# A decoder layer on eight cores: the first attention stage, the pooling stage and the first scores laid out anew

### What is the reference?

```python
xn = rms_norm(h, norm_mix_g)                 # x * rsqrt(mean(x*x) + eps) * g
proj = xn @ w_in                             # (B, S, 5120): u_pool 512 | q | k | v, 1536 each
y_pool = pool_mixer(u_pool, pool_w, pool_scale)
#   for windows w = 2, 4, 8, 16, on 128 channels each:
#   pooled = (trailing sum of w tokens of u) / min(pos + 1, w) - u
#   y_pool = (pooled @ pool_w[group]) * pool_scale
y_attn = dilated_mixture_attention(q, k, v)  # three groups of 4 heads, dilations 1, 4, 16, window 128*dilation
h = h + concat[y_pool, y_attn] @ w_out
h = h + (silu(rms_norm(h) @ w_gate) * (rms_norm(h) @ w_up)) @ w_down     # D_FF = 5632
h = h + sigmoid(rms_norm(h) @ w_pg) * (p @ w_pp)
y = rms_norm(h)
```

### What was edited?

- x: four buffers instead of three for the first four tiles (the fourth lies in two ring slots), with a new order of the x and weight transfers. The first pair's tiles are turned ahead of the first projection, with four banks for the turns of the first stage instead of two, and from the second pair on the tiles are taken in the order 2, 3, 0, 1.
- The norm vector for all partitions is no longer read as 128 rows (1 MB): one row is read, multiplied by a row of ones on TensorE (GS) and copied to `gba` by VectorE. The identity comes in on SyncE's queue and is cast by VectorE. The small constants and the bias tables come later.
- The first V2 projections start chunk by chunk in banks of their own (VS), and V2 and K2 steps of the second pair stand among those of the first.
- U: the matmul writes its bank in the order in which uT needs it, and ScalarE copies a bank in one instruction instead of four. The M matmul is split in four that write in the order wanted, and ScalarE copies it in two instructions instead of four.
- The windows of 8 and 16 tokens are summed by a running sum (`tensor_tensor_scan`, one instruction) instead of three or four additions; windows 2 and 4 stay as they were.
- U, M and UH have fixed banks. The mix blocks of the first half, some first scores and the mixed products of the W stage have new planned times and a new order.

```diff
+PAIR1 = 7 * FILL + 1.4
+
+
+def order_of(z):
+
+    p, i = divmod(z, 4)
+    return p, (i if p == 0 else (2, 3, 0, 1)[i])
+
+
+def number_of(p, q):
+
+    return 4 * p + (q if p == 0 else (2, 3, 0, 1)[q])
+
+
+def xbuf(z):
+    return z if z < 4 else (z - 1) % 3
+
+
+def xprev(z):
+    return z - (4 if z < 7 else 3)
+
+
 def norm_source(z):
 
-    p, q = divmod(z, 4)
-    base = 10 * FILL * p
-    return base + (20 - 10 * FILL, 27 - 10 * FILL, 2, 8)[q]
+    p, i = divmod(z, 4)
+    if p == 0:
+        return (-17.0, -15.0, -8.0, -4.2)[i]
+    if p == 1:
+        return (8.6, 16.0, PAIR1 + 9.0, PAIR1 + 4.2 * FILL)[i]
+    return PAIR1 + 10 * FILL * (p - 1) + (20 - 10 * FILL, 27 - 10 * FILL, 2, 8)[i]
...
+    at(34, "NBA")
+    for n in range(4):
+        at(-58 + 0.1 * n, "GS", n)
+        at(-57 + 0.1 * n, "E", ("GS", n))
     for z in range(32):
         tau = norm_source(z)
-        at(norm_source(z - 3) - 1.8 if z >= 3 else -50 + z, "X", z)
-        at(tau - 7.5, "SQ", z)
-        at(tau - 5.5, "RS", z)
-        at(tau - 4.8, "NM", z)
+        at(norm_source(xprev(z)) - 1.8 if z >= 4 else -50 + z, "X", z)
+        square = (-24, -20.5, -13.5, -9.5)[z] if z < 4 else tau - 7.5
...
         for hf in range(2):
             at(tau + 0.5 * hf, "TR", z, hf)
             at(tau + 0.5 * hf + 0.6, "E", ("TR", z, hf))
-            if z % 4 < 2:
+            if order_of(z)[1] < 2:
                 at(tau + 0.5 * hf + 0.61, "TAIL", z, hf)
+    for q in range(4):
+        for kk in range(3):
+            at((-1.8 if q == 3 else max((-13.4, -13.3, -6.8)[q], -13.4 + 4 * kk)) + 0.1 * q + 0.1 * kk, "VS", q, kk)
     t = 0
+    for q in range(4):
+        t = fill(t, FILL / 4, "V2", 0, q)
+    for h in range(4):
+        for half in range(2):
...
+            t = fill(t, FILL / 2, "K2", 0, half, h)
+        if h in (1, 2):
+            t = fill(t + 0.7, FILL, "V2", 1, h + 1)
+    for h in range(4):
+        t = fill(t, FILL / 2, "Q2", 0, h)
     for p in range(8):
 
-        halves = ((0, 1, 2, 3), ()) if p == 0 else ((0, 1), (2, 3))
-        for half in range(2):
-            for q in halves[half]:
+        if p == 1:
+            for h in range(4):
+                t = fill(t, FILL / 2, "K2", p, 1, h)
+        if p > 1:
+            for q in (2, 3):
                 t = fill(t, FILL, "V2", p, q)
             for h in range(4):
-                t = fill(t, FILL / 2, "K2", p, half, h)
-        for h in range(4):
-            t = fill(t, FILL / 2, "Q2", p, h)
+                t = fill(t, FILL / 2, "K2", p, 1, h)
+        if p > 0:
+            for q in (0, 1):
+                t = fill(t, FILL, "V2", p, q)
+            for h in range(4):
+                t = fill(t, FILL / 2, "K2", p, 0, h)
+            for h in range(4):
+                t = fill(t, FILL / 2, "Q2", p, h)
         for i in range(0, 8, 2):
             q, h = divmod(i, 4)
             items(t + 1.0 + 3.2 * i, [(2, p, q, h), (2, p, q, h + 1)])
...
+    seg.append(("U", t, t + 7.8 * FILL))
     for n in range(len(seg) - 1):
         key, a, b = seg[n]
         if key[1] < 0:
...
         at(a, "NB", key[0], key[1])
         at(a2 - 2.0, "NBS", key[0], key[1])
         for i in range(0, 16, 2):
-            items(a2 + 1.0 + (b2 - a2) * i / 16, [(key[0], key[1], i), (key[0], key[1], i + 1)])
+            first = 1.8 if seg[n + 1][0][0] in (0, "U") and seg[n + 1][0][1:] != (-1,) else 1.0
+            items(a2 + first + (b2 - a2) * i / 16, [(key[0], key[1], i), (key[0], key[1], i + 1)])
     last_items = seg[-1][2]
     start = t
     for c in (3, 2, 1, 0):
...
-            tm = tp + 0.75 * (c + 2) + 0.6
+            tm = tp + 0.75 * (c + 2) + (2.6 if c == 1 else 0.6)
             at(tm, "M", c, n)
             at(tm + 0.4, "E", ("M", c, n))
             if n == 3:
                 at(tm + 1.5, "MO", c)
+    turns = [-7.4, -3.95, 2.0, 8.3, 10.9, 14.3, 17.8, 21.2]
+    scales = [-17.0, -12.0, -7.0, -3.0, 7.0] + [x - 4.4 for x in turns[5:]]
...
-        mix_block(0, b, t - 20 + 4.2 * b)
+        turn, scale = turns[b], scales[b]
+        mix_block(0, b, t + (scale - 8.5 if b < 3 else turns[b - 3] + 0.5), t + scale - 2.2, turn - scale + 2.2)
     return t
 
 
...
-    for g in range(2):
-        for m in DOWNS:
+    for m in DOWNS:
+        for g in range(2):
             T = fill(T, SIXTEEN, "Z", t, "w", s, g, m)
...
     k = step[0]
+    if k == "VS":
+        return [("V", 2, step[2])]
     if k == "V2":
-        return [("V", 2, kk) for kk in range(4)]
+        return [("V", 2, kk) for kk in range(3 if step[1] == 0 else 0, 4)]
     if k == "K2":
         return [("K", 2, step[3])]
...
         k = s[0]
-        if k in ("V2", "K2", "Q2", "V", "K", "Q", "U", "UH", "M"):
+        if k == "GS":
+            where = ((5, 6, 7, 2)[s[1]], 0, 512)
+        elif k == "VS" and s[2] == 0:
+            where = ((0, 1, 2, 5)[s[1]], 0, 512)
+            PLACE[("V2", 0, s[1])] = where
+        elif k == "VS" or k == "V2" and s[1] == 0:
+            held = [(s, x[1]) if x[0] == ("VS", s[1] if k == "VS" else s[2], 0) and k == "V2" else x for x in held]
+            continue
+        elif k == "M":
+            where = (s[2] % 3 if s[1] == 0 else 0, 0, 512)
+        elif k == "UH":
+            where = (0, 0, 512)
+        elif k == "U":
+            where = (2 - s[2] % 2, 0, 512)
+        elif k in ("V2", "K2", "Q2", "V", "K", "Q"):
             where = (ring_a % 3, 0, 512)
             ring_a += 1
         elif k == "TR":
-            where = (3 + ring_t % 2, 0, 512)
+            where = ((3, 4, 6, 7)[ring_t % 4] if s[1] < 4 else 3 + ring_t % 2, 0, 512)
...
-        return s[1] % 4 < 2 or s[2] == 0
+        return s[2] == 0 or order_of(s[1])[1] < 2 and s[1] > 1
     if k == "T":
         return False
...
-        xb = [sb(f"xb{i}", [128, D], F32, R + 8192 * i) for i in range(3)]
+        xb = [sb(f"xb{i}", [128, D], F32, R + 8192 * i if i < 3 else RING + 8 * 4096) for i in range(4)]
         gba = sb("gba", [128, D], F32, R + 24 * K1)
         xn = [sb(f"xn{i}", [128, D], BF16, R + 32 * K1 + 4096 * i) for i in range(2)]
...
-                begun = step[0] == "W" and ("WA",) + step[1:] in STARTED
+                begun = step[0] == "W" and ("WA",) + step[1:] in STARTED or step[:2] == ("V2", 0)
                 if not begun:
                     free(step)
...
+                    pe.wait_ge(gba_in, 0)
+                    pe.wait_ge(ones_set, 0)
+                    nc.tensor.matmul(psum(s), ones[0:1, :], grow[0:1, 512 * n:512 * n + 512], start=True, stop=True
+                                     ).then_inc(filled.sem, filled.tick(s))
+                elif k == "VS":
+                    _, q, kk = s
+                    if kk == 0:
+                        free(s)
+                    for hf in range(2):
+                        pe.wait_ge(copied(("TR", q, hf)), ("TR", q, hf))
+                    have(("V", 2, kk))
+                    for j in range(4):
+                        k_ = 4 * kk + j
+                        lhs = H[:, k_, q * 128:(q + 1) * 128] if q < 2 else xa[:, k_, (q - 2) * 128:(q - 1) * 128]
+                        nc.tensor.matmul(psum(("V2", 0, q)), lhs, slots_n[SLOT[("V", 2, kk)]][:, j, :],
+                                         start=(kk == 0 and j == 0), stop=False)
+                elif k == "TR":
                     _, z, hf = s
                     free(s)
+                    pe.wait_ge(ident_made, 0)
                     pe.wait_ge(normed, z)
...
-                    nc.tensor.matmul(psum(s), poolw[:, c, :], pooled[pool_no(c, n) % 4][:], start=True, stop=True
-                                     ).then_inc(filled.sem, filled.tick(s))
+                    for m in range(4):
+                        cols = slice(128 * m, 128 * m + 128)
+                        inst = nc.tensor.matmul(psum(s)[:, cols].rearrange("p (r b l) -> p l b r", r=4, b=4), poolw[:, c, :],
+                                                pooled[pool_no(c, n) % 4][:, cols].rearrange("p (l b r) -> p l b r", b=4, r=4),
+                                                start=True, stop=True)
...
-                view = uT[c % 2][:, 16:2064].rearrange("p (n m l b r) -> p r b l m n", n=4, m=4, l=8, b=4, r=4)
-                for b in range(4):
-                    inst = put(view[:, r, b], src[:, b * 128:(b + 1) * 128].rearrange("p (l m n) -> p l m n", l=8, m=4))
-                inst.then_inc(done.sem, done.tick(s))
+                view = uT[c % 2][:, 16:2064].rearrange("p (n m x r) -> p r x m n", n=4, m=4, x=32, r=4)
+                put(view[:, r], src.rearrange("p (x m n) -> p x m n", x=32, m=4)
+                    ).then_inc(done.sem, done.tick(s))
             elif k == "M":
                 _, c, n = s
...
-                    sv = src[:, m * 128:(m + 1) * 128].rearrange("p (l b r) -> p r b l", l=8, b=4)
-                    if m < 2:
-                        dst = hn[:, c, 4 * m + n, :]
-                    else:
-                        dst = mo[c % 2][:, 4 * (m - 2) + n, :]
```

(128 more changed lines are left out.)

6 lines of the change are left out of this document (1 added, 5 removed).

### Where does the old version spend its time?

The page is one execution under the profiler, slowest core; times in us unless marked ns, Lnnn a source line. Parts: engine busy times, 40 slices in busy tenths (PEclk is TensorE's granted clock), DMA queues, the critical chain, the costliest instruction groups (busy, mean ns, idle before and its releaser), DMA issues.

```text
span 3047.6 us, 44298 instructions; the slowest of 8 cores (3034.3 to 3047.6 us)
## 1 busy us (share of the span) xinstructions
PE 2945.6 (97%) x18368; PEld 1731.3 (57%) x18368; DVE 1667.8 (55%) x2819; ACT 968.3 (32%) x1924; POOL 199.2 (7%) x378
## 2 busy tenths in 40 slices
PE   5999999999979999999999999989999999999998
PEld 3777755555437448448458444464476475484443
DVE  2454312213565657567667553856666576575545
ACT  3555313323442421221221242505212212212424
POOL 1000000000000000000001010000000000001000
PEclk9999999999999999999999999999999999999999
DMA  9333332222154454554654645764544445546442
GB/s 217 111 108 119 69 71 42 42 51 47 25 171 91 84 88 86 90 83 77 103 85 83 113 90 117 203 163 80 88 84 85 93 73 97 89 85 112 90 97 111
DMA packets 102808, 290.25 MB, mean 95 GB/s; under 512 B 35536, under 2 KB 39248, under 8 KB 95568
## 3 DMA queue, kind: packets, MB, share of 16 engines
q0 software_dynamic: 54368, 196.27, 36.8%
q1 hardware_dynamic: 41712, 83.61, 8.5%
q10 hardware_dynamic: 6528, 7.54, 0.8%
HBM read 459.31 MB, written 24.31 MB: 159 GB/s over the span
## 4 chain that ended last, share of the span: by engine, by line
PE 67%; ACT 3%; DVE 2%; issue 1%; DMA 1%; ACTq 0%; POOL 0%; DVEq 0%
PE bank L1048 33%; PE bank L1089 14%; PE bank L807 12%; PE bank L845 3%; PE bank L788 3%; ACT xnb L1315 1%; PE bank L983 1%; PE bank L1112 1%; DMA ring<-wo 1%; ACT hn L1254 1%; DMA recf<-rec_d 0%; DVE ff L1541 0%; ACT hn L1245 0%; DVE Tp L1809 0%; PE bank L975 0%
## 5 line engine op out<-in xcount | busy, mean ns | idle before, releaser
L788 PE MATMUL bank<-xa,ring 128*128 128x512 bf16 (+1 forms) x2304 | 409.0, 334 | 5.5 <-ACT uT L1219 3.8
L807 PE MATMUL bank<-ring,hn 128*128 128x512 bf16 x1536 | 347.6, 381 | 4.5 <-ACT mo L1234 2.5
L1048 PE MATMUL bank<-A,ring 128*128 128x512 bf16 x1344 | 317.5, 379 | 0.0
L788 PEld LDWEIGHTS bank<-xa,ring 128*128 128x128 bf16 x2304 | 223.2, 98 | 157.9 <-issue 6.8
L1048 PE MATMUL bank<-hn,ring 128*128 128x512 bf16 x1344 | 303.8, 379 | 0.0
L807 PEld LDWEIGHTS bank<-ring,hn 128*128 128x128 bf16 x1536 | 150.0, 98 | 183.0 <-issue 6.6
L1048 PEld LDWEIGHTS bank<-A,ring 128*128 128x128 bf16 x1344 | 131.5, 98 | 158.5
L1048 PEld LDWEIGHTS bank<-hn,ring 128*128 128x128 bf16 x1344 | 131.5, 98 | 158.5
L807 PE MATMUL bank<-ring,xa 128*128 128x512 bf16 x768 | 172.4, 379 | 0.9 <-DVE xa L1146 0.9
L1564 DVE TENSOR_TENSOR h<-bank,h 128x512 f32<-128x512 f32 x224 | 149.4, 682 | 39.5 <-PE bank L845 28.6
L1048 PE MATMUL bank<-A,w1q 128*128 128x512 bf16 x672 | 158.7, 379 | 0.0
(11 more groups left out here) (166 smaller groups left out, 4406.1 us busy)
## 6 DMA issues: line engine op xcount, KB each, us to landing
ring<-wg POOLq DMA_DIRECT2D x88, 512.0 KB, 6.9
ring<-wu POOLq DMA_DIRECT2D x88, 512.0 KB, 7.0
ring<-wd POOLq DMA_DIRECT2D x88, 512.0 KB, 7.1
xb<-xs SPq DMA_DIRECT2D x32, 1024.0 KB, 6.3
ring<-wi POOLq DMA_DIRECT2D x40, 512.0 KB, 13.5
ring<-wo POOLq DMA_DIRECT2D x32, 512.0 KB, 8.4
ring<-wl POOLq DMA_DIRECT2D x32, 512.0 KB, 11.0
out<-yb SPq DMA_DIRECT2D x16, 1024.0 KB, 5.0
```

The source lines that it names most:

```text
L788: inst = nc.tensor.matmul(dst, lhs(k), rhs(k), start=(k == 0), stop=(k == KC - 1))
L807: inst = nc.tensor.matmul(dst, lhs(k), slots_n[SLOT[c]][:, kk, :], start=(n == 0 and kk == 0 and not begun), stop=(n == len(cs) - 1 and kk ...
L1048: inst = nc.tensor.matmul(psum(s), w_[:, kk, :], a_[:, kk, :], start=(m in (4, 3) and kk == 0), stop=(m not in (4, 3) and kk == 7), skip_g ...
```

### What were the times without the change?

| | before |
|---|---|
| time, median of 3 runs | 3052.25 us (3050.62 to 3054.13) |
| the profiled execution | 3049.45 us |
| its span (slowest core, core 3) | 3047.6 us |
| spans of the eight cores | 3034.3 to 3047.6 us |
| mean granted clock of TensorE | 0.993 to 0.995 |
| PE busy | 2945.6 us (97%) |
| DVE busy | 1667.8 us (55%) |
| ACT busy | 968.3 us (32%) |

### Faster or slower?

Change in run time: -1.0%.

The changed kernel took 3021.78 us (median of four runs; one of the four was disturbed and is left out of the ratio, and the three others lie between 3018.0 and 3023.38 us) against 3052.48 us (four runs). The ratio is 0.9895, with a 95% interval of 0.9876 to 0.9915: 1.05% faster, some 32 us. The profiled execution has spans from 3006.7 us to 3021.6 us, where before had 3034.3 to 3047.6 us.

The account below looks back on a forecast made before the run. TensorE, busy for 97% of the span, was taken to bound the kernel. 9 us from the first stage and about 9 us from the pooling and W stages made 18 us off 3052.25, so 3034 us, range 3020 to 3047.

Parts of the forecast that it names:

- the two terms of 9 us: 9 us from TensorE's idle time in the first 70 us, and about 9 us from the pooling and W stages.
- The first stage, forecast 9 us: First 70 us: norm row saves 4.9 us, bias tables (2.5 us) move later, early V2 work gives 2 to 3 us.
- ScalarE's relief in the pooling stage: Pooling stage: 48 of 64 uT copies go; at 0.6 us per full bank, 16.8 us fall to about 10.
- VectorE's relief: Pooling stage: 28 additions at 0.69 us, 19 us, give way to eight running sums costing less even at twice an addition each.
- Mix blocks that can start earlier because both engines are lighter: Pooling and W stages: both engines free banks and finish pooled blocks earlier, so mix blocks can start earlier; not sized separately.
- The records' scalings and transfers: Pooling and W stages: the eight scalings of the records, 14.0 us, and the transfers behind them were to stay.
- The pooling and W stages in all, forecast 9 us with the clock: 784 to 920 us: about 9 of TensorE's 23.9 idle us saved, including the clock that returns.
- the reordered W products as a reason for a loss: W stage waits at its joins, one part of the strongest opposing case, 3060 us; slower had chance 0.06.

### Why was the prediction right in its direction and short in its size?

The main cause of the outcome: the pooling and W stages of the first half lost 20.1 of 191.2 us because TensorE's work there, and the work that frees its banks, came in a better order. When the planned times of the mix blocks, those of scores and M, the fixed banks and the order of the W products were put back one at a time, the four losses came to 17.8 us in sum; with the lighter instructions of VectorE and ScalarE put back, both together, the kernel stayed at a ratio of 0.9894 to before, where the whole change has 0.9895.

- **The time and its direction.** 3034 us within 3020 to 3047 us was forecast, 18 us less than before; 3021.78 us was measured, 31 us less by the medians. It lies inside the range, near its fast end, and that is in part luck: the two terms of 9 us were both off, in opposite directions, and the second was argued from lighter engines, which gave nothing.
- **The first stage, forecast 9 us: the term was sized too large.** With nothing but the new first stage in place the kernel was 0.14% faster, 4.3 us (0.6 to 7.6 us). The norm vector's megabyte did go, and TensorE did get work earlier (63.8 instead of 42.1 us busy in the first 80 us on core 3). But the saved bytes were divided by the old rate, and the rate did not stay:

```profile
DMA packets 4410, 17.49 MB, mean 219 GB/s; under 512 B 958, under 2 KB 1598, under 8 KB 3134
```

  is core 3 of before in its first 80 us, and the same of after is

```profile
DMA packets 4161, 16.04 MB, mean 201 GB/s; under 512 B 766, under 2 KB 1529, under 8 KB 3065
```

  On the eight cores the rate was 219 to 231 GB/s before and 196 to 213 GB/s after. Nine profiled executions have the new first stage, that of the kernel after and those of the eight kernels with something undone. On their 72 cores the time up to ScalarE's first copy of a K bank of group 1, which ends this part of the kernel, goes with the rate (correlation -0.92): it was 434.2 us in the median of the twelve cores with 218 GB/s or more and 442 us in that of the ten with 196 GB/s or less, against 441.2 us before. So the cores that kept about the old rate gained 7 of the 9 us. Whether the rate sets the time, or later work holds up the transfers, is not shown. The new order has more transfers wait for a landing: each of the first four weight chunks waits for an x tile and each of the next eight for the chunk two ahead of it, where before three chunks waited; that this is the reason was not tried.

  There is a second reason in the trace. Up to that copy TensorE's idle time fell from 36.9 to 22.1 us (medians of eight cores), but its busy time rose from 404.8 to 415.9 us. 7.2 of these 11.1 us are the multiplication of the norm row, which runs while TensorE has nothing else to do; the rest is the same work taking longer. The early work came in pieces with gaps, at a granted clock of 0.76 and 0.73 from 20 to 40 us on core 3, where the first V2 matmuls took 0.461 and 0.519 us on average, against 0.379 us for later ones. And once the transfers had caught up TensorE stopped where it had not before. Windows of core 3 from 80 to 100 us, before:

```profile
80.00:100.00 20.00, 20.00 (x175) 15.10 (x173) 10.10 (x18) 9.96 (x23) 0.00 (x0) 1.00 0.34 109
```

  and after, where the 3.7 us of idle time are waits for copies of H and K and for a softmax:

```profile
80.00:100.00 20.00, 16.33 (x140) 11.27 (x139) 10.06 (x26) 11.48 (x23) 0.00 (x0) 1.00 0.43 161
```

- **ScalarE's relief in the pooling stage, forecast as 16.8 us down to about 10 us: this step failed.** A copy of a full U bank was put at 0.6 us, and took 1.05 us, so the sixteen took 16.8 us, no less than the 64 small ones. For M ScalarE did save, 20.5 us down to 15.1 us, but TensorE paid 3.4 us for it (9.3 instead of 5.9 us). Put back alone, the old layout left the stage at 169.4 us against 171.1 us.
- **VectorE's relief: sized rightly, and of no effect.** Eight running sums cost 1.28 us each, 10.3 us, in place of 28 additions and 19.3 us; under twice an addition each, as the prediction bounded it. With the additions back the stage took 171.2 us. In the order that the change gives, VectorE's 9 us are not on the path; whether they would be in the old order was not tried.
- **Mix blocks that can start earlier because both engines are lighter: right that it pays, wrong in the reason.** Their old times put back cost 5.4 us. The prediction had this as a consequence of the lighter engines; with both engines' old instructions put back and the new times kept, the stage took 170.1 us, so it came from the planned times alone. The records' scalings and transfers stayed, as it said, and one of the transfers (11.3 us on the chain of waits) now stands behind TensorE's longest wait there, 5.3 us for a scaled record.
- **The pooling and W stages in all, forecast 9 us with the clock: too small.** They gave 20.1 us, and 2.4 us more ahead of them, from 338.4 to 336.0 us, where the scores' new start times took away two stops of 0.8 us each; nothing was forecast for these. Banks of its own for U (3.6 us), the times of scores and M (5.1 us) and the order of the W products (3.7 us) were not priced. The prediction even had the reordered W products as a reason for a loss; their stops of 0.65 us, four of them in each half, stood in the trace of before. In the profiled executions the first stage (2.3 us), the scores ahead of the pooling stage (2.4 us) and these stages (20.1 us) come to 24.8 of the 32 us; some 5 us more in the second half by the order of the W products are likely, not shown.

The running sum's price agrees with the Trainium skill, "DVE: opcode table, instruction layouts, handler registers and perf-mode slots", section "Datapath and trigger behaviour", by which `tensor_tensor_scan` runs at half throughput: 1.28 us against 0.69 us for an addition of the same shape.

### What carries over to other kernels?

In a stage where one engine is the limit and three others take turns to feed it, list the limiting engine's waits one by one and price each by the change that removes it (a bank of its own, a later request, two interleaved groups); four such parts here came to 17.8 us in sum, against 17.9 us for everything undone at once. A wait that names an engine does not say that the engine has too much work: the longest wait of before in this stage was for VectorE's pooled blocks (4.8 us on core 3), and with the new order in place 9 us of additions put back on VectorE did not bring it back. Ask first whether the work was asked for too soon or stood behind other work. Take an engine's load from its busy time, never from count times mean, since small operations overlap. When bytes are taken out of a transfer-bound start, ask whether the new order keeps as many transfers in flight, or the saved bytes come back as a lower rate.

### What did the hardware show beside that?

- A strided output can double a matmul's time, or cost nothing. M was split in four matmuls of 128 columns that write single fp32 elements 32 apart: four took 0.44 us on the chain of waits, where one of 512 columns had taken 0.22 us before, and where four of 128 columns with a plain output (the product of probabilities and values, the turns of the probabilities) take 0.22 us in the same stretch. So it is the strided output and not the split. The U matmul also writes in a permuted order, but in runs of 16 elements, and sixteen of them took 3.45 us before and after. The Trainium skill, "PSUM — Partial Sum Buffer", section "Specifications (TRN2)", says that any access pattern that is not contiguous slows matmuls significantly; M agrees, and U, in runs of 16, does not.
- ScalarE's copy of 128 x 512 fp32 out of a bank takes 1.05 us when it scatters into uT and 0.586 us when it writes straight (the copies into t in the W stage).
